# Four units instead of three ahead of the norm's statistics, with two weights' low-half passes put last

**Profile.** How to read it: one execution, slowest core, us unless ns; L and a number is a source line. 1 busy time by engine, 2 the same in 40 slices (tenths; PEclk the granted TensorE clock), 3 DMA queues, 4 the chain that set the end, 5 groups by cost and what they waited for, 6 DMA issues and landing times.

```text
span 1054.4 us, 20209 instructions
## 1 busy us (share of the span) xinstructions
PE 1045.9 (99%) x7249; PEld 1030.7 (98%) x7249; DVE 672.6 (64%) x1234; ACT 549.5 (52%) x944; POOL 205.8 (20%) x327
## 2 busy tenths in 40 slices
PE   8999999999999999999999999999999999999998
PEld 8899999999999999999999999999999999999998
DVE  6986467777777753334976665767777777433365
ACT  6665575555555543335766545655555555333344
POOL 2310223222223310003200102212222332100000
PEclk9999999999999999999999999999999999999999
DMA  9633245555555555555455445375554545455532
GB/s 246 183 87 104 85 141 149 160 161 157 154 145 147 152 153 149 149 151 160 121 140 142 104 116 143 92 148 166 170 159 142 152 145 159 141 150 152 158 103 71
DMA packets 285325, 150.37 MB, mean 143 GB/s; under 512 B 7840, under 2 KB 282232, under 8 KB 285272
## 3 DMA queue, kind: packets, MB, share of 16 engines
q1 hardware_dynamic: 283576, 146.16, 49.6%
q0 software_dynamic: 1392, 3.30, 1.0%
q10 hardware_dynamic: 304, 0.18, 0.1%
HBM read 145.54 MB, written 4.08 MB: 142 GB/s over the span
## 4 chain that ended last, share of the span: by engine, by line
PE 92%; DVE 3%; ACT 2%; DMA 1%; SPq 1%; issue 0%; ACTq 0%; DVEq 0%
PE bank L694 27%; PE bank L695 27%; PE bank L696 27%; PE bank L721 2%; DMA raw<-in_w_att_in 1%; PE bank L724 1%; PE bank L1129 1%; PE bank L734 1%; DVE wl L1628 1%; PE bank L1031 1%; DVE hL L1632 0%; ACT S_sb L1307 0%; DVE xT L1654 0%; ACT wh L1278 0%; PE bank L1170 0%
## 5 line engine op out<-in xcount | busy, mean ns | idle before, releaser
L1628 DVE TENSOR_TENSOR wl<-raw,wh 128x1024 fp32r<-128x1024 f32 x270 | 334.5, 1239 | 247.7 <-ACT wh L1278 245.7
L694 PE MATMUL bank<-hH,wh 128*128 128x320 f32 x1280 | 399.5, 312 | 0.1
L696 PE MATMUL bank<-hH,wl 128*128 128x320 f32 x1280 | 395.5, 309 | 0.0
L695 PE MATMUL bank<-hL,wh 128*128 128x320 f32 x1280 | 395.5, 309 | 0.0
L1278 ACT ACTIVATE wh<-raw 128x1024 fp32r<-128x1024 f32 x270 | 284.6, 1055 | 164.7 <-PE bank L696 148.5
L694 PEld LDWEIGHTS bank<-hH,wh 128*128 128x128 f32 x1280 | 240.3, 188 | 1.3 <-issue 0.5
L695 PEld LDWEIGHTS bank<-hL,wh 128*128 128x128 f32 x1280 | 240.4, 188 | 0.2
L696 PEld LDWEIGHTS bank<-hH,wl 128*128 128x128 f32 x1280 | 240.2, 188 | 0.0
L694 PE MATMUL bank<-hidden_hi,wh 128*128 128x320 f32 x720 | 223.5, 310 | 0.5 <-ACT mix L1493 0.5
L695 PE MATMUL bank<-hidden_lo,wh 128*128 128x320 f32 x720 | 222.5, 309 | 0.0
L696 PE MATMUL bank<-hidden_hi,wl 128*128 128x320 f32 x720 | 222.5, 309 | 0.0
(11 more groups left out here) (356 smaller groups left out, 986.4 us busy)
## 6 DMA issues: line engine op xcount, KB each, us to landing
raw<-in_w_ffn_up SPq DMA_DIRECT2D x128, 512.0 KB, 4.0
raw<-in_w_ffn_down SPq DMA_DIRECT2D x64, 512.0 KB, 3.9
raw<-in_w_rec_in SPq DMA_DIRECT2D x24, 512.0 KB, 3.9
raw<-in_w_att_in SPq DMA_DIRECT2D x18, 512.0 KB, 5.4
raw<-in_w_ple_gate SPq DMA_DIRECT2D x16, 512.0 KB, 4.1
raw<-in_w_att_out SPq DMA_DIRECT2D x8, 512.0 KB, 3.9
raw<-in_w_rec_out SPq DMA_DIRECT2D x8, 512.0 KB, 3.9
raw<-in_w_ple SPq DMA_DIRECT2D x4, 512.0 KB, 3.5
```

What stands on the lines that cost most here:

```text
L694: mmul(out, a, rh[:, k, :], start=first, stop=False)
L695: mmul(out, a, rl[:, k, :], start=False, stop=False)
L696: m = mmul(out, b, rh[:, k, :], start=False, stop=last)
L1628: V.tensor_tensor(wl[:, u % R, :], raw[:, u % R, :], wh[:, u % R, :].bitcast(F32), ALU.subtract).then_inc(lo_ready, 1)
```

**Timings so far.**

- time, median of 3: 1056.92 us (1055.92 to 1057.9)
- span of the profiled execution: 1054.4 us (no device time of its own is recorded beside it)
- TensorE busy: 1045.9 us, 99%
- VectorE, ScalarE, GpSimd busy: 672.6, 549.5, 205.8 us
- chain that ended last: TensorE, VectorE, ScalarE: 92%, 3%, 2%

**Reference program.**

```python
x = x + rmsnorm(mix, ln_mix_post)              # mix: output projection of the mixer
g, u = split(rmsnorm(x, ln_ffn_pre) @ w_ffn_up)      # 1024 -> 2 x 4096
f = (gelu(causal_conv3(g)) * u) @ w_ffn_down         # 4096 -> 1024
x = x + rmsnorm(f, ln_ffn_post)
x = x + sigmoid(x @ w_ple_gate) * (pe @ w_ple)       # 1024 -> 1024
```

**Patch.** At the up projection and at the gate of both layers, `ahead` with three units becomes `ahead_four`. Units 0 and 1 run all three passes per tile; units 2 and 3 run the two `wh` passes only, unit 3 `lag` tiles behind (3 at the up projection, 2 at the gate). The `wl` passes of units 2 and 3 (`weights_low`, 8 matmuls each) come after it. At the up projection they stand on either side of `spread_rms`, behind `stats`. The splits `lo` of the two units move behind VectorE's tile loop (at the gate that of unit 4 too). ScalarE's `hi` of unit 3 of the up projection is cut into two halves, behind tiles 1 and 2 instead of ahead of tile 5.

```diff
+            def ahead_four(us, gs, rh, rl, hi_wait, lo_wait, lag, summed=None):
+                out = [gbank(gi)[:, 0:T] for gi in gs]
+                def high(n, k):
+                    mmul(out[n], wh[:, us[n] % R, k * P:(k + 1) * P], rh[:, k, :], start=k == 0, stop=False)
+                def low(n, k):
+                    m = mmul(out[n], wh[:, us[n] % R, k * P:(k + 1) * P], rl[:, k, :], start=False, stop=n < 2 and k == 7)
+                    if n < 2 and k == 7:
+                        m.then_inc(unit_used, 1)
+                for k in range(8):
+                    hi_wait(k)
+                    if summed and 2 <= k < DIRECT + 2:
+                        pe.wait_ge(sem("sq"), 8 * NORMS[summed] + k - 1)
+                        tile_sums(k - 2, k == 2)
+                    for n in range(2):
+                        if k == 0:
+                            bank_free(pe, gs[n])
+                            pe.wait_ge(lo_ready, us[n] + 1)
+                        high(n, k)
+                        mmul(out[n], wl[:, us[n] % R, k * P:(k + 1) * P], rh[:, k, :], start=False, stop=False)
+                    if k == 0:
+                        bank_free(pe, gs[2])
+                        pe.wait_ge(hi_ready, us[2] + 1)
+                    high(2, k)
+                    lo_wait(k)
+                    for n in range(3):
+                        low(n, k)
+                    if k >= lag:
+                        if k == lag:
+                            bank_free(pe, gs[3])
+                            pe.wait_ge(hi_ready, us[3] + 1)
+                        high(3, k - lag)
+                        low(3, k - lag)
+                for k in range(8 - lag, 8):
+                    high(3, k)
+                    low(3, k)
+            def weights_low(u, gi, rh):
+                pe.wait_ge(lo_ready, u + 1)
+                for k in range(8):
+                    m = mmul(gbank(gi)[:, 0:T], wl[:, u % R, k * P:(k + 1) * P], rh[:, k, :], start=False, stop=k == 7)
+                m.then_inc(unit_used, 1)
...
-                ahead(range(u0, u0 + AHEAD), range(g0, g0 + AHEAD), hH, hL,
-                      *prenorm_waits(f"ffnpre{l}"), summed=f"ffnpre{l}")
+                ahead_four(range(u0, u0 + 4), range(g0, g0 + 4), hH, hL, *prenorm_waits(f"ffnpre{l}"), lag=3, summed=f"ffnpre{l}")
                 stats(f"ffnpre{l}")
-                bank_free(pe, g0 + 3)
-                unit(u0 + 3, gbank(g0 + 3)[:, 0:T], hH, hL, hook=rms_at(f"ffnpre{l}", 5))
+                weights_low(u0 + 2, g0 + 2, hH)
+                spread_rms(f"ffnpre{l}")
+                weights_low(u0 + 3, g0 + 3, hH)
...
+                gates = [gid(f"gate{l}", i) for i in range(4)]
+                ahead_four(range(u0, u0 + 4), gates, OH, OL,
+                           lambda k: pe.wait_ge(sem("xs_hi"), 8 * l + k + 1), lambda k: pe.wait_ge(sem("xs_lo"), 8 * l + k + 1), lag=2)
+                weights_low(u0 + 2, gates[2], OH)
+                weights_low(u0 + 3, gates[3], OH)
...
-                for i in range(AHEAD, 8):
+                for i in range(4, 8):
...
+            def hi_half(u, half):
+                c = slice(512 * half, 512 * half + 512)
+                if half == 0:
+                    act.wait_ge(raw_landed[u % R], 16 * (u // R + 1))
+                    act.wait_ge(unit_used, u - R + 1)
+                ins = A(wh[:, u % R, c], raw[:, u % R, c], ACT.Copy)
+                if half:
+                    ins.then_inc(hi_ready, 1)
...
-                    if j == 5:
-                        hi(UNITS[f"ple_a{l}"] + R)
                     x_added(act, f"mixpost{l}", j)
                     prenorm(l, j, 80)
+                    if j in (1, 2):
+                        hi_half(UNITS[f"ple_a{l}"] + R, j - 1)
...
-            def postnorm(stage, low, lag, between):
-                if 0 in between:
-                    lo(between[0])
+            def postnorm(stage, low, lag, behind):
...
-                    if j + 1 in between and j + 1 < KT:
-                        lo(between[j + 1])
...
-                lo(between[KT])
+                for u in behind:
+                    lo(u)
...
-                postnorm(f"mixpost{l}", lambda j: prenorm_lo(f"ffnpre{l}", l, j, 80), 1, {1: UNITS[f"out{l}"] + 7 + R, 8: UNITS[f"ple_a{l}"] + R})
+                postnorm(f"mixpost{l}", lambda j: prenorm_lo(f"ffnpre{l}", l, j, 80), 1, [UNITS[f"up{l}"] + 2, UNITS[f"up{l}"] + 3])
...
-                postnorm(f"ffnpost{l}", x_lo, 1, {1: u + 2, 8: u + 3})
+                postnorm(f"ffnpost{l}", x_lo, 1, [u + 2, u + 3, u + 4])
...
-                    lo(UNITS[f"gate{l}"] + i + R)
+                    if i:
+                        lo(UNITS[f"gate{l}"] + i + R)
```

More of the change, by code:

```diff
@@ L50 @@
 N_UNITS = at
-AHEAD = 3
 FIRST = 2
@@ L1225, in _ @@
                 u0 = UNITS[f"gate{l}"]
-                ahead(range(u0, u0 + AHEAD), [gid(f"gate{l}", i) for i in range(AHEAD)], OH, OL,
-                      lambda k: pe.wait_ge(sem("xs_hi"), 8 * l + k + 1), lambda k: pe.wait_ge(sem("xs_lo"), 8 * l + k + 1))
+                gates = [gid(f"gate{l}", i) for i in range(4)]
[3 more added lines that the diff above has]
+                weights_low(u0 + 3, gates[3], OH)
                 def turn_y(half):
```

**Forecast.** The prediction took TensorE to bound the kernel almost without a gap. Its terms, 1.05 + 0.3 + 2 x 0.15 = 1.65 us, added to 1056.92 us gave 1058.5 us, with a range of 1055.8 to 1060.4 us.

**Effect.** The kernel needs nearly the same time, 0.46% more.

With the change the kernel takes 1061.57 us (median of 4 runs, 1060.82 to 1062.55), before it 1056.81 us in the same comparison. The ratio is 1.0046, with a 95% interval from 1.0034 to 1.0059: slower by 4.8 us. The span of the profiled execution went from 1054.4 to 1059.0 us. TensorE's busy time hardly moved (1045.9 to 1046.3 us), so the time went into idle stretches.

The account below looks back on a forecast made before the run.

Parts of the forecast that it names:

- Later sums in layer 1: Layer 1's up projection: 80 matmuls instead of 72 ahead of the square sums, so the loop starts about 1.05 us later.
- Each gate 0.15 us: Both gates: TensorE has one matmul less to do before its wait for tile 1, costing about 0.15 us each.
- Layer 0's up projection: VectorE's shorter loop gives back most of the delay from later sums; the loop over other units starts about 0.3 us later.
- The strongest way that the prediction saw to the other side: Shorter chain from sums to `gp`; VectorE's loop frees 1.1 us in layer 0, half a microsecond per gate: 1054.8 us.

**Why the prediction was right in direction and wrong in size.**

The prediction said slower by 1.65 us, 1058.5 us (the sum gives 1058.57), and at most 1060.4 us; the kernel took 1061.57 us, 4.8 us more than before. The main cause is not the order of TensorE's matmuls, which the sum dealt with, but where the change put the splitting and rounding of weights on VectorE and ScalarE. Putting three of these back (the split of unit 4 at the gate, that of unit 2 and ScalarE's rounding of unit 3 at layer 1's up projection), with four units still over the tiles, gave 1057.47 us against 1056.14 us before: 1.3 us slower instead of 4.8. The lengths below are those of stretches between the same events in the traces. Two steps failed, the price of the first gate and the missing price for moved splits and roundings at layer 1's up projection.

- **A late load, foreseen not at all: 1.8 us, the largest term.** The split of layer 1's unit 2, moved behind the tile loop, frees its slot later. The next load into it was issued at 686.0 us instead of some 15 us sooner, met GpSimd's stores of two memory states, and took 12.5 us instead of 4.2 without them; TensorE then stood 1.50 us for that weight. With that split alone put back between the first two tiles, layer 1's loop over the other up units was 1.99 us shorter; with the stores left out and the load as late, it was also 1.99 us shorter. Either condition missing, the cost is gone. In the kernel before, loads beside these stores took 11.6 and 12.5 us too, but TensorE waited for none of them. The sum counted the moved split as VectorE's work alone and put at nothing what its end releases.
- **Later sums in layer 1: forecast 1.05 us, right.** Eight more matmuls stand ahead of the square sums, and the time from there to the loop is about as long as before (4.48 us against 4.67), so TensorE runs out of work: layer 1's stretch up to the loop is 0.97 us longer than before once the side effects are undone. Rounding and splitting unit 4 ahead of the root took the wait of 0.97 us for the first scaled result away and brought the time to 1056.09 us, which shows the chain to be the reason.
- **ScalarE's halves in layer 1: missed, 0.77 us.** The change rounds unit 3 in two halves, behind tiles 1 and 2, and the sum had no term for it. The first half may not start before the embedding blocks have used the old weights. In layer 1 these run late, ScalarE stood 1.92 us, tile 2 came late and TensorE idled 0.52 us. With the rounding in one piece ahead of tile 5 again, the stretch up to the loop was 0.77 us shorter. In layer 0 the blocks end earlier and there was no such wait.
- **Each gate 0.15 us: right in layer 1 (0.17 us), wrong in layer 0 (1.05 us).** The step that failed is "each gate costs about 0.15 us", which stopped at TensorE's wait for tile 1. VectorE also had to split unit 4 before the first gate product, and waited 1.07 us for ScalarE's rounding of it. Everything it does for the gate came later, and TensorE waited 0.66 us at the next layer's input; with that split alone put back into the gate loop, behind the first product, the wait was gone and the stretch 0.90 us shorter, which leaves the 0.15 us.
- **Layer 0's up projection, forecast 0.3 us later: 0.02 us.** VectorE's shorter tile loop gave the idle time back, and the 0.98 us wait at the loop ate it. With the three splits and roundings put back and unit 4's rounding and splitting moved ahead of the root, that wait was gone and the stretch 0.80 us shorter than before. This is the only place where the purpose of the order shows; in the change as it was made nothing was left of it.

The strongest way that the prediction saw to the other side, a shorter chain from the sums, came only in a small part with the change (0.36 us in layer 0, 0.19 us in layer 1), because `hi` and `lo` of unit 4 stayed behind the root. With the three put back, moving these two ahead of it brought no more than a tie with the kernel before.

**What to carry to other kernels.**

A split, copy or rounding that moves on an engine with time to spare also moves what its end releases: here a slot, and through it a load. List for every moved instruction who waits for its end and when that one is next needed, and look at what else the DMA engines have in that stretch. Where the busiest engine is 99% busy, reordering its work wins at most its idle time, while a statistic that now starts later needs either more work behind it or a shorter chain.

**What the runs showed of the hardware that was not expected.**

A 512 KB weight load that landed in 4.2 us without two stores issued by GpSimd, one of 512 KB and one of 2 KB, took 12.5 us beside them. In the worst window the DMA engines moved 16 GB/s at a busy share of 0.91, and 194 GB/s at 0.68 without the stores; a high busy share did not mean that much was moved. The 2 KB store took 11.8 us from issue to landing, the 512 KB one 3.6 us, and the worst window lies behind the landing of the larger one. The Trainium skill, "DMA: Bandwidth & Descriptors", section "Specifications", gives 512 bytes as the least piece for full rate. From 684 to 702 us there were 102 packets under 512 bytes with the stores and 64 without; whether these are the reason is not shown, as no run separates the two stores.
